# Second block's attention woven with the gates' products, first token tile without unseen keys, scores whole in fp32, preparation beside the projection

## What was changed

The diff touches the mixer of the second block on all engines; products, loads and their order on SyncE stay. In words:

- **Preparation** runs beside "in2" and no longer beside the gates: its pieces stand between in2's steps, three signals (`s_ready`) replace one, and only the scaling and rotation of the third attention's heads and the lambda stay behind the last step.
- **Gates** are cut in 24 half pieces of 12 products (6 steps by 2 tiles by 2 halves of the rows), and one is put at the end of each of the nine index rounds and of fifteen of the 21 head rounds (`GATE_ROUND`). They use one result bank (5) and not two. ScalarE reads them out plainly; the sigmoid of a whole tile row comes at the end, and the merge's reading waits for it (`s_open`). The casts and cuts of gate weights are spread over the rounds too.
- **Scores** are one float32 product each, from q and k copied whole; VectorE's cut of them goes. The turning has one bank (6) in place of two.
- **First token tile**: `seen(t)` leaves out the second 128 keys for t = 0 in scores, masks, maxima, exponentials, relu, picking, weights' turning (three turns for four) and value sums (three products for four).
- **Mask and maximum** are one VectorE instruction; the squares of the third attention's rows are summed head by head, its gain is put on when the rows are turned (`hi_attended`, `lo_attended`), and three of the four turnings stand in the last three rounds. The rows go to AH and AL (the store of the feed-forward's weights), since xh and xl still hold the gates' input.
- **Merge** takes rows 2 to 7 first and rows 0 and 1, of the first attention, last (`BRANCHES2`, `arrived`); the fourth turning stands ahead of these.

The core of the diff:

```diff
+BRANCHES2 = [(1, 4, range(2, 4)), (2, 5, range(4, 8)), (0, 3, range(0, 2))]
+IDX_ROUNDS, HEAD_ROUNDS = 8 + 1, 16 + 5
+GATE_HALVES = [(i, t, u) for i in range(6) for t in range(NT) for u in range(2)]
+GATE_ROUND = list(range(IDX_ROUNDS)) + [IDX_ROUNDS + i for i in (0, 1, 2, 3, 4, 6, 7, 9, 10, 12, 13, 15, 16, 18, 19)]
...
+        def gate_half(l, i, t, u):
+            s = STEP["gate2", l] + i
+            p, par = POS[s][t], s % 2
+            if u == 0:
+                await_read(T, *ORDER[p - 1])
+            if t == 0:
+                T.wait_ge(s_lo, 2 * s + 1 + u)
+            for k in range(4 * u, 4 * u + 4):
+                mm = three(bank[5][:, :], (xh[:, k, :], xl[:, k, :]), (wh[:, par, k, :], wl[:, par, k, :]), t, k == 0, k == KT - 1)
...
         def tensor_index(l):
+            T.wait_ge(s_ready, DEPTH + 3 * l + 1)
...
-                        mm = three(halves(b)[:, t, :], q, kk, t, True, True)
+                        mm = T.matmul(halves(b)[:, t, seen(t)], q, kk[:, seen(t)], start=True, stop=True)
...
+                tensor_gates(l, i)
+        def tensor_mix2(l):
...
+                    for t in range(NT):
+                        for k in range(t + 1):
+                            c0 = weights_at(k, t)
+                            ins = T.transpose(bank[2 + b][:, c0:c0 + P], PR[:, b, t, k * P:(k + 1) * P], ident[:, :])
...
+                tensor_gates(l, IDX_ROUNDS + i)
+                if i in (17, 18, 19):
+                    turn_attended(l, i - 17)
+        def tensor_merge2(l):
+            n = 4 * TURN["att2", l]
+            def arrived(k):
+                if k == 0:
+                    turn_attended(l, 3)
+                T.wait_ge(s_xlo, n + (k // 2 or 4))
+            s = STEP["merge2", l]
+            piece(s, 0, BRANCHES2, amid=lambda k: arrived(k) if k % 2 == 0 else None, x=(AH, AL))
+            piece(s + 1, 0, BRANCHES2, x=(AH, AL))
...
-                multiply_all(("gate2", l))
-                T.wait_ge(s_ready, DEPTH + l + 1)
                 tensor_index(l)
-                turn_heads(("mix2", l))
-                T.wait_ge(s_av_out, HEAD["mix2", l] + 16)
-                turn_rows(("att2", l), U, prepared="dve")
+                tensor_mix2(l)
+                tensor_merge2(l)
...
+        def vector_prepare_2(l):
+            yield
+            arrived(1)
+            head_squares(A2Q, 5)
+            yield
+            head_scale(A2Q, 5, [(0, 4, gain(0)), (4, 1, gain(1))], n)
+            for c0, nh in ((A2Q, 5), (IQ, 9)):
+                turn_by_angles(c0, nh)
...
+            yield
+            arrived(3)
+            head_squares(B2Q, 8)
+            yield
+            head_scale(B2Q, 8, [(0, 4, gain(2)), (4, 4, gain(3))], n + 1)
+            turn_by_angles(B2Q, 8)
+            V.engine_nop().then_inc(s_ready, 1)
+            yield
+            arrived(5)
+            head_squares(C2Q, 16)
...
+            yield
+            yield
+            head_scale(C2Q, 16, [(0, 8, gain(4)), (8, 8, gain(5))], n + 2)
+            turn_by_angles(C2Q, 16)
...
+        def vector_mix2(l):
...
+                    for t in range(NT):
+                        i_ = V.tensor_tensor_reduce(SM[:, b, t, seen(t)], halves(b)[:, t, seen(t)], d["bias"][:, t, seen(t)], d["scale"], GONE,
+                                                    ALU.add, ALU.max, mx[:, t:t + 1])
...
+                lo_gates(l, IDX_ROUNDS + i)
+            lo_cut(STEP["merge2", l] + 1)
+            lo_attended(l, 3)
...
-                vector_linear(("in2", l), read_scaled_to(Z, ("in2", l)), first_cut=False)
-                vector_linear(("gate2", l), beside=vector_prepare_2(l))
+                vector_linear(("in2", l), read_scaled_to(Z, ("in2", l)), beside=vector_prepare_2(l), first_cut=False)
...
+        def scalar_gates(l, r):
+            for f, (i, t, u) in enumerate(GATE_HALVES):
+                s = STEP["gate2", l] + i
+                if GATE_ROUND[f] == r - 1 and u == 1:
+                    c = rms_at(("in2", l), t)
+                    K.wait_ge(s_mm, POS[s][t] + 1)
+                    K.activation(G[:, t, i * CH:(i + 1) * CH], bank[5][:, :], ACT.Copy, scale=rs[:, c:c + 1]).then_inc(s_read["act"], 1)
+            for f, (i, t, u) in enumerate(GATE_HALVES):
+                if GATE_ROUND[f] == r and f % 4 in (0, 1):
+                    hi_cut(STEP["gate2", l] + i + 1, (f % 4,))
...
+        def scalar_mix2(l):
...
+                if i > 17:
+                    hi_attended(l, i - 18)
+            hi_attended(l, HEAD_ROUNDS - 18)
+            hi_cut(STEP["merge2", l] + 1)
+            K.preload_act_table(ACT.Sigmoid)
+            for t in range(NT):
+                await_read(K, STEP["gate2", l] + 5, t)
+                K.activation(G[:, t, :], G[:, t, :], ACT.Sigmoid).then_inc(s_open, 1)
```

## The computation

```python
def hybrid_mixer_2(h, cos, sin, w_in, qk_g, lam_p, subln_g, w_branch, w_out, lam_init):
    proj = h @ w_in
    (qa, ka, va, qi, ki, wi, qb, kb, vb, qc, kc, vc, ga, gb, gc) = jnp.split(proj, offsets, axis=-1)
    ...
    o_a = dsa_attention(qa, ka, va, qi, ki, wi)      # 4 heads, 64 best keys by an index of 8 heads
    o_b = moba_attention(qb, kb, vb.reshape(B, S, B_HEADS, HEAD_DIM))       # 4 heads
    o_c = diff_attention(qc, kc, vc.reshape(...), lam, lam_init, subln_g)   # 4 pairs of heads
    ...
    merged = jax.nn.sigmoid(ga) * y_a + jax.nn.sigmoid(gb) * y_b + jax.nn.sigmoid(gc) * y_c
    return merged @ w_out
```

## The kernel as it stood

| | us |
|---|---|
| median of three runs | 3273.31 (3269.95 to 3275.30) |
| the profiled execution's own time | 3279.59 |
| its span, first to last instruction | 3278.3 |
| second block, layer 0: from the first gate product to the first merge product | 175.9 |
| second block, layer 1: the same | 178.9 |
| TensorE busy over the span | 3037.8 (93 %) |
| VectorE busy over the span | 2153.8 (66 %) |
| ScalarE busy over the span | 1584.3 (48 %) |

### Its profile

The page is one execution under the profiler, slowest core; times in us unless marked ns, Lnnn a source line. Parts: engine busy times, 40 slices in busy tenths (PEclk is TensorE's granted clock), DMA queues, the critical chain, the costliest instruction groups (busy, mean ns, idle before and its releaser), DMA issues. The chain is left out here.

```text
span 3278.3 us, 36871 instructions
## 1 busy us (share of the span) xinstructions
PE 3037.8 (93%) x14147; PEld 2514.7 (77%) x14147; DVE 2153.8 (66%) x2770; ACT 1584.3 (48%) x1964; POOL 115.7 (4%) x136
## 2 busy tenths in 40 slices
PE   6989899899887999999999699998889999988899
PEld 5777678688776888888888578877678888877687
DVE  5776544565655888988889654578644555577554
ACT  3443344345333777777777544444343444343343
POOL 2000000100000000000000000010000000000000
PEclk9989899896996999999999899996899999977999
DMA  7424255541433999999999455550255555520453
GB/s 206 154 91 160 97 192 184 146 165 40 165 120 128 352 343 365 359 354 339 337 349 370 157 193 192 164 198 1 77 192 182 190 185 171 174 102 26 154 181 128
DMA packets 302420, 629.61 MB, mean 192 GB/s; under 512 B 19754, under 2 KB 136544, under 8 KB 302240
## 3 DMA queue, kind: packets, MB, share of 16 engines
q1 hardware_dynamic: 281952, 553.52, 48.3%
q10 hardware_dynamic: 14960, 57.68, 5.1%
q0 software_dynamic: 5328, 16.00, 2.0%
HBM read 626.07 MB, written 1.05 MB: 191 GB/s over the span
## 5 line engine op out<-in xcount | busy, mean ns | idle before, releaser
L537 PE MATMUL bank<-w_hi,xT_hi 128*128 128x512 f32 (+2 forms) x2736 | 1084.0, 396 | 58.2 <-DVE xT_lo L1036 21.8
L538 PE MATMUL bank<-w_lo,xT_hi 128*128 128x512 f32 (+2 forms) x2736 | 1065.2, 389 | 0.0
L539 PE MATMUL bank<-w_hi,xT_lo 128*128 128x512 f32 (+2 forms) x2736 | 1064.8, 389 | 0.0
L958 DVE TENSOR_TENSOR w_lo<-raw_gu,w_hi 128x2048 fp32r<-128x2048 f32 (+1 forms) x266 | 593.5, 2263 | 229.0 <-ACT w_hi L1616 228.4
L1616 ACT CAST w_hi<-raw_gu 128x2048 fp32r<-128x2048 f32 (+1 forms) x266 | 492.8, 1889 | 477.2 <-PE bank L539 201.7
L537 PEld LDWEIGHTS bank<-w_hi,xT_hi 128*128 128x128 f32 x2736 | 524.1, 192 | 171.1 <-issue 35.7
L539 PEld LDWEIGHTS bank<-w_hi,xT_lo 128*128 128x128 f32 x2736 | 522.7, 191 | 107.4
L538 PEld LDWEIGHTS bank<-w_lo,xT_hi 128*128 128x128 f32 x2736 | 524.4, 192 | 101.4 <-issue 1.0
L1342 DVE TENSOR_TENSOR down_lo<-raw_down,down_hi 128x2048 fp32r<-128x2048 f32 x55 | 126.1, 2293 | 311.9 <-ACT down_hi L1763 311.9
L1763 ACT CAST down_hi<-raw_down 128x2048 fp32r<-128x2048 f32 x55 | 104.9, 1907 | 242.5 <-PE bank L703 242.5
L1455 DVE TENSOR_TENSOR w_lo<-gates,w_hi 128x1024 fp32r<-128x1024 f32 (+1 forms) x150 | 168.5, 1166 | 1.0 <-ACT w_hi L1806 0.8
(11 more groups left out here) (311 smaller groups left out, 4027.2 us busy)
## 6 DMA issues: line engine op xcount, KB each, us to landing
raw_gu<-in_w_in SPq DMA_DIRECT2D x168, 512.0 KB, 4.6
raw_down<-in_ffn_w_down ACTq DMA_DIRECT2D x55, 1024.0 KB, 5.0
raw_gu<-in_moe_w_gu SPq DMA_DIRECT2D x90, 512.0 KB, 7.1
raw_gu<-in_ffn_w_gate SPq DMA_DIRECT2D x88, 512.0 KB, 4.4
raw_gu<-in_ffn_w_up SPq DMA_DIRECT2D x88, 512.0 KB, 5.7
gates<-in_moe_w_gu SPq DMA_DIRECT2D x82, 512.0 KB, 6.7
gates<-in_moe_w_down SPq DMA_DIRECT2D x66, 512.0 KB, 5.9
raw_gu<-in_moe_w_down SPq DMA_DIRECT2D x48, 512.0 KB, 6.2
```

Source lines behind the costliest of these rows:

```text
L537: T.matmul(acc, ah[:, tok], bh, start=start, stop=False)
L538: T.matmul(acc, ah[:, tok], bl, start=False, stop=False)
L539: return T.matmul(acc, al[:, tok], bh, start=False, stop=stop)
L958: V.tensor_tensor(wl[:, par, 4 * u:4 * u + 4, 0:width], rawg[:, 4 * u:4 * u + 4, 0:width], wh[:, par, 4 * u:4 * u + 4, 0:width].bitcast(F3 ...
```

## Measured

The kernel now needs 2.8% less time.

| | before | after |
|---|---|---|
| median of four runs, us | 3271.63 (3250.08 to 3275.30) | 3180.03 (3167.40 to 3215.15) |
| ratio, 95% interval | | 0.972 (0.9647 to 0.9794) |
| the profiled execution: time, span | 3279.59, 3278.3 | 3215.15, 3213.8 |

The forecast was 3194. The two profiled spans can't be subtracted as they stand: the heads of the first block, which the change doesn't touch, run at a mean clock of 1.00 in some executions and near half of it in others. Columns as in the earlier trace rows.

What follows compares the result with a forecast made beforehand. Attention was taken as a three-engine chain, at half clock for half its time, beside gates where TensorE works alone. Layers -38.3 and -41.3, start +0.4: -79.2 us, from 3279.6 to 3200.4; median 6.3 lower, 3194, range 3164 to 3224.

Steps and rivals of the forecast that it cites:

- The first seam: Between in2 and the gates: VectorE's late preparation delays the last read, so the first gate product starts 6.5 us later.
- The woven stretch: First gate product to first merge product: 119.4 us of TensorE work, 123.1 with slow start and waits.
- a slow start: Start of the gates after a 6 us wait: nine products 0.2 us late each, +1.7 us.
- the 2 us for waits: TensorE's waits inside the woven index and head rounds: 2 us taken, bounds 0 and 12.
- The merge's edge: First merge piece: TensorE waits for the fourth turning's cut queued behind the second step's cuts, +8 us a layer.
- The sum: Whole kernel: -38.3 us in layer 0, -41.3 in layer 1, +0.4 at the start, -79.2 in all.
- second rival: At both seams: no waits, reads and cuts come in time, down to 3162 us; 3155 to 3178, chance 0.13.
- attention is a chain through three engines: Second block before the change: attention limited by hand-overs between engines, at half clock for half of its time.
- the step that asked whether the others keep up: Woven stretch: VectorE busy 85 us, ScalarE 72, both below TensorE's 119, so waits should be rare.
- first rival: Woven rounds chained by waits through single banks 5 and 6, half a microsecond each: 3220 us; 3210 to 3260, chance 0.16.
- The first tile and not the whole product pays on TensorE: Scores in the rounds: whole products with the first tile halved cost 0.85 us, hardly less than 0.90 in three parts.
- The clock: TensorE in the woven rounds: granted clock taken as 1.0; the rival of a falling clock, slower, had chance 0.04.

Runs made afterwards that it cites:

- reads_first: Changed kernel; at in2's end VectorE reads the last two results between the two halves of the first gate step's cut, squares after: 3172.05 us, 0.9733.
- casts_later: Changed kernel with queue orders at in2's end and the merge's edge mended, and ScalarE's gate-weight casts one round later: 3142.32 us, 0.9692.
- fourth_cut_first: Changed kernel; VectorE cuts the fourth turning of attended rows ahead of the merge's second-step cuts: 3164.42 us, 0.971 of the kernel before.
- after_again: The changed kernel run once more, unchanged, as base for the other runs: 3170.08 us, 0.9755 of the kernel before.
- before_whole: Kernel before, with second-block scores as one whole float32 product from plain copies of q and k, without VectorE's cuts: 3261.47 us, 0.9977.
- gates_apart: Changed kernel with the weave alone undone, the 24 gate half pieces in a row before the index on two banks: 3204.93 us, 0.9868.
- apart_all_keys: Changed kernel with the weave undone and all 256 keys for both tiles: 3228.21 us, 0.9936 of the kernel before.
- all_keys: Changed kernel with the first tile's unseen keys put back, all 256 keys: 3215.16 us, 0.9852 of the kernel before.
- busy_vector: Changed kernel with one more 128 by 512 subtraction on VectorE in each of 30 rounds, awaited by nobody: 3170.14 us, 0.9705.
- three_part: Changed kernel with scores in three products of short float32 parts, VectorE cutting q and k, one turning bank: 3230.32 us, 0.99.

## Afterwards

### Why the prediction was right, and where not

**The first seam** was put at +6.5. Inside in2 TensorE stalls for 1.3 us (1.5 forecast) and in2 takes 1.6 more. The first gate product starts 6.4 us after in2's last one where it started 1.9 after it: 1.6 + 4.6 = +6.2, released by the read that was named. reads_first shows the cause.

**The woven stretch** was put at 123.1: 121.9 and 121.2. The terms hold: 119.4 us of work against 118.9 busy at 1.00 in casts_later, VectorE 81.1 (85 as an upper bound), ScalarE 68.6 (72). The 1.7 us for a slow start were 2.7 (121.9 in place of casts_later's 119.2, with the same idle time), and the 2 us for waits were 0.3.

**The merge's edge** was put at +8: 78.0 - 71.2 = +6.8, and +6.9 in layer 1. The wait is the 7.6 us of the sum. From the merge's first to its last product it is 33.2 and 32.7 us where it was 24.4 and 25.3: +8.8 and +7.4. In layer 0 eleven products start late behind the wait (2307.03 to 2311.88) where nine were counted. The stage as a whole gains less, mostly because its last wait, before the next half feed-forward, falls from 8.3 and 7.6 to 6.7 and 7.0 us; the forecast has no term for that. fourth_cut_first shows the cause of the 7.6 us.

**The sum.** 79.2 us were forecast, 85.8 came in the mixers; the three terms are off by 0.3 to 1.9 us a layer. The other half of the gap from 3194 to 3180 lies outside: the forecast carried over a profile with one of the first block's head stages near half clock, and the runs differ in how many they have, 23 to 24 us each. So the median's agreement is in part luck: 3180 is the middle between 3168.58 and 3191.48, and after_again's 3170.08 lies not in the 3178 to 3210 that had the best chance but in the second rival's 3155 to 3178, although both seams wait. The 0.2 % (6.5 us) that the forecast took for what a measurement can tell was too little: after_again's six runs spread over 26 us. It is the stages that bear the forecast out, not the median.

**What failed.** Two readings that the sum didn't need. First, "attention is a chain through three engines". TensorE was busy for 84.4 of the 91.9 us at a clock of two thirds; its own work was the limit. The 7.5 us of waits that I had counted were all that a shorter chain could give, and I read them too lightly. before_whole takes 15 us of VectorE out of that chain and gains nothing. Why the clock stood at two thirds there is not shown.

Of the 54 us that the stretch loses in layer 0, gates_apart still has 37, so between these two executions the weave itself is worth 17. Of these, 3.7 are TensorE's idle time (4.0 less 0.3). The other 13.3 are the same work done in less time, at 0.98 where index and heads apart had 0.76. The price moves with that clock: with all keys on both sides (apart_all_keys less all_keys) it is 18.3 us in layer 0 and 7.6 in layer 1. The 37 split by stretch into 6.4 for the rotations behind the gates, 12.1 for normalising and turning, and 21.3 for index and heads, less 2.7 in the gates. No run takes these parts back one by one. The 6.4 are paid again in the changed kernel, as the +6.2 ahead of the gates.

Second, the step that asked whether the others keep up. It counted busy time, 85 of 119, and "two or three banks or buffers for each hand-over", though banks 5 and 6 are single, as its own first rival says. "The first tile and not the whole product pays on TensorE" is so by TensorE's prices. But with three parts the woven rounds cost 17 us more, since the change has one turning bank, and the next turn would wait for a cut in VectorE's queue. Busy time shows no order: 99.8 us cost nothing in busy_vector, 95.6 cost 17 in three_part. The first rival expected half a microsecond in each round; it was three long waits. Whole products alone give nothing (before_whole); here they take VectorE out of the loop through that bank.

**The clock.** 1.0 was forecast in the rounds. The trace has 0.98 in the woven rounds, with one dip behind the first seam's wait, and 1.00 in casts_later; index and heads apart are at 0.76 to 0.93. The Trainium skill, "TensorE: Matmul & The Clock Gate", Part 4, says that the full clock does not engage for turns, which do not count as TensorE being busy the same way. Here they did not pull the gates' clock down (0.98 and 1.00 with turns in nearly every round), and the rule can't alone decide the level: the first block's heads, the same turns and products with 2.0 and 1.6 us of idle time, ran at 1.00 and at 0.55.

### What to carry to other kernels

Dense products laid between the rounds of an attention paid twice here, for TensorE's idle time and, far more, for its clock. Price the second from the granted clock of the rows, not from a count of engines in the chain, and expect it to differ between executions. Then look at the two ends of the weave, at what each in-order queue has standing ahead of the one small instruction that TensorE waits for: here moving cuts, reads and casts within the queues of VectorE and ScalarE was worth 33 us. Where a buffer is single, ask which engines stand in its loop and what else stands in their queues; their busy share does not tell.

### What the runs showed of the hardware

The granted clock of a stage of small products is not fixed by its program. The first block's heads took 36.4 us at 1.00 or 60.2 at 0.55, and in apart_all_keys the same 392 products ran at 0.79 in one layer and 0.93 in the next, 10.7 us apart. So the time of one execution of these kernels moves by some 23 us per stage without any change; only stages that ran at the same granted clock could be compared to a microsecond.
